# Moving the split activations of a two-block model by multiples of 64 bytes against the weights

**Profile.** One profiled execution on the slowest core, in us unless ns is written; L12 is line 12 of the kernel. 1 busy time (PEld: TensorE's weight loads), 2 busy tenths in 40 slices (PEclk: granted clock), 3 DMA queues, 4 the chain that ended last, 5 costly groups with the idle time before them and its releaser, 6 DMA issues. The chain is left out here.

```text
span 2074.6 us, 37951 instructions
## 1 busy us (share of the span) xinstructions
PE 2039.4 (98%) x14911; PEld 1891.6 (91%) x14911; DVE 1695.1 (82%) x2106; ACT 1223.3 (59%) x1535; POOL 481.8 (23%) x254
## 2 busy tenths in 40 slices
PE   9999999999999999999999999999999999999997
PEld 9999999999999999999999999999877777777775
DVE  6787868668677887868667767998799999999998
ACT  5335565654334444565654336444478888888886
POOL 4994000007941992000008920000000000000000
PEclk9999999999999999999999999999999999999999
DMA  9775554257765774544257754445669999999994
GB/s 267 270 253 182 164 162 148 97 170 236 253 225 184 257 258 161 177 151 160 82 173 244 262 173 146 129 142 177 240 262 370 370 375 367 372 367 369 368 373 189
DMA packets 239229, 483.74 MB, mean 233 GB/s; under 512 B 10644, under 2 KB 179008, under 8 KB 222752
## 3 DMA queue, kind: packets, MB, share of 16 engines
q1 hardware_dynamic: 227168, 444.11, 61.1%
q0 software_dynamic: 11360, 37.21, 5.4%
q10 hardware_dynamic: 608, 1.12, 0.2%
HBM read 481.31 MB, written 1.09 MB: 233 GB/s over the span
## 5 line engine op out<-in xcount | busy, mean ns | idle before, releaser
L821 PE MATMUL misc<-xhl,ring_low 128*128 128x256 f32 x1568 | 437.3, 279 | 0.0
L820 PE MATMUL misc<-xhl,high_b 128*128 128x256 f32 x1376 | 384.9, 280 | 0.0
L822 PE MATMUL misc<-xhl,high_b 128*128 128x256 f32 x1376 | 383.7, 279 | 0.0
L821 PEld LDWEIGHTS misc<-xhl,ring_low 128*128 128x128 f32 x1568 | 294.7, 188 | 0.8
L3305 DVE TENSOR_TENSOR ring_low<-ring,high_b 128x2048 fp32r<-128x2048 f32 x128 | 287.0, 2283 | 0.6 <-issue 0.6
L2566 DVE TENSOR_TENSOR ring_low<-ring,high_b 128x2048 fp32r<-128x2048 f32 x92 | 252.2, 2780 | 12.6 <-ACT high_b L1919 12.3
L820 PEld LDWEIGHTS misc<-xhl,high_b 128*128 128x128 f32 x1376 | 259.5, 189 | 0.9
L822 PEld LDWEIGHTS misc<-xhl,high_b 128*128 128x128 f32 x1376 | 260.0, 189 | 0.0
L2279 ACT ACTIVATE high_b<-ring 128x2048 fp32r<-128x2048 f32 x124 | 235.7, 1914 | 34.1 <-DMA ring<-in_w_dram 33.3
L1807 POOL TENSOR_SCALAR arena<-arena,cact 128x1024 f32<-128x1024 f32 x56 | 223.3, 3987 | 5.7 <-DMA arena<-in_w_ada_dram 2.4
L1951 ACT ACTIVATE misc<-arena 128x256 f32<-128x256 f32 x66 | 25.7, 389 | 309.4 <-DVE arena L2618 309.4
(11 more groups left out here) (494 smaller groups left out, 5559.1 us busy)
## 6 DMA issues: line engine op xcount, KB each, us to landing
ring<-in_w_dram SPq DMA_DIRECT2D x128, 1024.0 KB, 7.7
ring<-in_w_in_dram SPq DMA_DIRECT2D x72, 1024.0 KB, 5.4
ring_d<-in_w_dram SPq DMA_DIRECT2D x128, 512.0 KB, 4.9
ring<-in_ffn_w_gate_dram SPq DMA_DIRECT2D x44, 1024.0 KB, 5.4
ring<-in_ffn_w_up_dram SPq DMA_DIRECT2D x44, 1024.0 KB, 9.0
ring_d<-in_ffn_w_down_dram SPq DMA_DIRECT2D x88, 512.0 KB, 7.0
arena<-in_w_ada_dram POOLq DMA_DIRECT2D x48, 512.0 KB, 4.9
ring<-in_w_out_dram SPq DMA_DIRECT2D x20, 1024.0 KB, 4.9
```

The lines of the kernel that those rows point to most:

```text
L820: pe.matmul(dst, wh, ml, start=start, stop=False, **kw)
L821: pe.matmul(dst, wl, mh, start=False, stop=False, **kw)
L822: return pe.matmul(dst, wh, mh, start=False, stop=stop, **kw)
```

**Timings so far.**

| what | value |
|---|---|
| time, median of 3 runs | 2078.26 us (2073.81 to 2078.41) |
| span of the profiled execution | 2074.6 us |
| TensorE products busy | 2039.4 us (98%), 14,911 products |
| TensorE weight loads busy | 1891.6 us (91%) |
| VectorE busy | 1695.1 us (82%) |
| ScalarE busy | 1223.3 us (59%) |
| granted TensorE clock, by slice | 9 tenths or more in all 40 slices |

**Reference program.**

```python
def first_block(x, ...):
    for i in range(2):
        x = x + 0.5 * swiglu(rms_norm(x, ffn1_norm[i]), ffn1_w_gate[i], ffn1_w_up[i], ffn1_w_down[i])
        h = rms_norm(x, mix_norm[i])
        z, xbc, dt_raw, q, k, v = jnp.split(h @ w_in[i], splits, axis=-1)
        ...   # ssd_mixer(conv(xbc)) and dilated_attention(q, k, v)
        x = x + jnp.concatenate([y_ssd, y_att], axis=-1) @ w_out[i]
        x = x + 0.5 * swiglu(rms_norm(x, ffn2_norm[i]), ffn2_w_gate[i], ffn2_w_up[i], ffn2_w_down[i])
    return x

def swiglu(x, w_gate, w_up, w_down):      # 1024 -> 2816 -> 1024
    return (jax.nn.silu(x @ w_gate) * (x @ w_up)) @ w_down

def second_block(x, c, ...):
    ...   # a convolution and a gated linear attention, then a mixture of 32 experts, then a norm
```

**Patch.** The tiles of x get offsets of their own inside xhl, which has 128 spare floats. In stage u the first high tile begins at SHIFT_X[u] floats, the seven others follow behind a gap of 16 floats (64 bytes), and the low tiles repeat this 2,080 floats further on. An "even" pair is one whose weights and moving tile lie an even multiple of 64 bytes apart, an "odd" pair one at an odd multiple. Before, all tiles of x form odd pairs with the weights; after, the first tile (k = 0) forms even pairs and the seven others odd ones. The offset of the seven others goes from 0, 32, 0, 0, 32, 0 floats to 32, 64, 96, 64, 32, 96 floats in stages 0 to 5. Everything else is the change of `xh[:, k, :]` to `xh[k]`.

```diff
-SHIFT_X = {0: 0, 1: 32, 2: 0, 3: 0, 4: 32, 5: 0}
+SHIFT_X = {0: 16, 1: 48, 2: 80, 3: 48, 4: 16, 5: 80}
+GAP = 16
...
+        def apart(a, first, gap):
+            step = KD * SEQ + 2 * gap
+            return [[a[:, at:at + SEQ] for at in
+                     (first + i * step + k * SEQ + (gap if k else 0) for k in range(KD))] for i in range(2)]
+
-        rows_at = {u: halves_of(xhl, SHIFT_X[u], KD) for u in SHIFT_X}
+        rows_at = {u: apart(xhl, SHIFT_X[u], GAP) for u in SHIFT_X}
...
                     for k in range(KD):
                         mm = three(b[:, g * SEQ:(g + 1) * SEQ], high_part(n)[:, k, cs], low_part(n)[:, k, cs],
-                                   xh[:, k, :], xl[:, k, :], k == 0, k == KD - 1)
+                                   xh[k], xl[k], k == 0, k == KD - 1)
```

More of the change, by code:

```diff
@@ L891, in first_block @@
                         to = b[:, g * SEQ:(g + 1) * SEQ]
-                        pe.matmul(to, wh[:, k, :], xh[:, k, :], start=(k == 0 and g == 0), stop=False,
+                        pe.matmul(to, wh[:, k, :], xh[k], start=(k == 0 and g == 0), stop=False,
                                   skip_group_check=True)
-                        pe.matmul(to, wl[:, k, :], xh[:, k, :], start=False, stop=False, skip_group_check=True)
+                        pe.matmul(to, wl[:, k, :], xh[k], start=False, stop=False, skip_group_check=True)
                 for g, (wh, wl) in enumerate(parts):
@@ L897, in first_block @@
                         pe.wait_ge(xl_ready, before + k + 1)
-                        mm = pe.matmul(b[:, g * SEQ:(g + 1) * SEQ], wh[:, k, :], xl[:, k, :], start=False,
+                        mm = pe.matmul(b[:, g * SEQ:(g + 1) * SEQ], wh[:, k, :], xl[k], start=False,
                                        stop=(k == KD - 1), skip_group_check=True)
@@ L923, in products @@
                             ready(k // 2)
-                        mm = pe.matmul(to, w[:, k, cs], m[:, k, :], start=start and k == 0, stop=stop and k == KD - 1)
+                        mm = pe.matmul(to, w[:, k, cs], m[k], start=start and k == 0, stop=stop and k == KD - 1)
                     return mm
@@ L1095, in project @@
                     for k in range(KD):
-                        mm = three(to[:, t * BLK:(t + 1) * BLK], xh[:, k, ts], xl[:, k, ts],
+                        mm = three(to[:, t * BLK:(t + 1) * BLK], xh[k][:, ts], xl[k][:, ts],
                                    high_w_part(b)[:, k, :], low_part(n)[:, k, :], k == 0, k == KD - 1)
@@ L1116, in ssd_and_projections @@
                         for k in range(KD):
-                            mm = three(b[:, c * SEQ:(c + 1) * SEQ], wh[:, k, cs], wl[:, k, cs], xh[:, k, :], xl[:, k, :],
+                            mm = three(b[:, c * SEQ:(c + 1) * SEQ], wh[:, k, cs], wl[:, k, cs], xh[k], xl[k],
                                        k == 0, k == KD - 1)
@@ L1880, in rows_high @@
                         act.wait_ge(x_ready, PAIRS * (u - 1) + k // 2 + 1)
-                        act.mul(xh[:, k, :], xT[:, k, :], gain(k)).then_inc(xh_ready, 1)
+                        act.mul(xh[k], xT[:, k, :], gain(k)).then_inc(xh_ready, 1)
                     act.activation(squared, xT.rearrange("p k s -> p (k s)"), ACT.Square).then_inc(squares_in, 1)
@@ L1888, in rows_high @@
                         k = 2 * q + kk
-                        ins = act.mul(xh[:, k, :], b[:, kk * SEQ:(kk + 1) * SEQ], gain(k))
+                        ins = act.mul(xh[k], b[:, kk * SEQ:(kk + 1) * SEQ], gain(k))
                     ins.then_inc(xh_ready, 1)
@@ L2524, in rows_low @@
                         dve.wait_ge(xh_ready, tiles_before(u) + k + 1)
-                        dve.scalar_tensor_tensor(out=xl[:, k, :], in0=xT[:, k, :], scalar=gain(k),
-                                                 in1=xh[:, k, :].bitcast(F32), op0=ALU.mult, op1=ALU.subtract)\
+                        dve.scalar_tensor_tensor(out=xl[k], in0=xT[:, k, :], scalar=gain(k),
+                                                 in1=xh[k].bitcast(F32), op0=ALU.mult, op1=ALU.subtract)\
                             .then_inc(xl_ready, 1)
@@ L2537, in rows_low @@
                         k = 2 * q + kk
-                        ins = dve.scalar_tensor_tensor(out=xl[:, k, :], in0=b[:, kk * SEQ:(kk + 1) * SEQ],
-                                                       scalar=gain(k), in1=xh[:, k, :].bitcast(F32), op0=ALU.mult,
+                        ins = dve.scalar_tensor_tensor(out=xl[k], in0=b[:, kk * SEQ:(kk + 1) * SEQ],
+                                                       scalar=gain(k), in1=xh[k].bitcast(F32), op0=ALU.mult,
                                                        op1=ALU.subtract)
```

**Estimate beforehand.** TensorE, busy 98% of the span, was taken as the bound. Even pairs adding 1.1 us against a few microseconds' gain at best from new odd distances gave 2075 us, range 2050 to 2087 us.

**After the run.** The kernel now needs 0.52% more time.

The changed kernel takes 2086.55 us (median of 9 runs, 2083.2 to 2088.53), the kernel before 2074.35 us (median of 9 runs, 2068.7 to 2078.41): 12.2 us slower, a ratio of 1.0052 with a 95% interval of 1.0037 to 1.0067. The profiled executions differ by 2084.8 - 2074.6 = 10.2 us, at a granted clock of 0.997 after and 0.996 before.

A forecast was written before the change was run, and what follows sets the result against it.

The forecast's parts named there:

- TensorE bounds the kernel, and the time is the number of products times their pitch: Whole kernel: TensorE is busy 98% of the span, so time is products, 6,528 of x, times start-to-start distance, count unchanged.
- The x stages run at a pitch of 0.1178 us: Third of the six stages reading x: 27 products take 3.18 us, 0.1178 us each, taken as the x stages' own pitch.
- Even pairs are 1.3 ns dearer, 816 of them make 1.1 us: First feature tile in the x stages: 816 products at 1.3 ns extra add 1.1 us, nothing that can be measured.
- The new odd distances cost nothing and may gain a few microseconds: Other 5,712 products of x: 26 us gain if all reached the lower pitch; a few microseconds at best expected.
- The strongest way to the other side, 8.7 ns for each of 816 even products, 2085 us: First-tile products: even pairs carry the output projection groups' whole difference, adding 7.1 us; slower by over 0.3% had chance 0.24.

**Why the prediction was wrong.**

The main cause of the slowdown: products of x run at one of two paces, 0.1133 us from start to start (the short pitch) or 0.1177 us (the long one), and in the changed kernel the feed-forward stages no longer run their chains of x at the short one. Nearly every chain of 48 products takes 5.64 to 5.66 us in these stages of the changed kernel, even where the products just ahead of it ran at 0.1133 us; the kernel before ran parts of them at 5.44 us a chain. Its runs spread from 2067.49 to 2086.48 us (23 runs), and the changed kernel's nine runs (2083.2 to 2088.53 us) lie at the slow end of that.

How much the change costs depends on how many fast stretches an execution of the kernel before happens to hold: against two later samples of it, with medians of 2078.56 and 2076.68 us, the cost is 8.0 and 9.9 us and not 12.2. Between the two profiles the whole chains of the four feed-forward stages, with the products between them, account for 0.6 + 1.3 + 1.1 + 4.5 = 7.5 of the 10.2 us. The 4.5 us are those of the last stage, 166.0 us after and 161.5 before; in a second profile of the kernel before the same stage took 165.7 us.

By their times the two parts of the change don't add up. With the new distances and no even tile the kernel took 2081.33 us, a ratio to the kernel before of 1.0016 (0.9996 to 1.0036). With the even first tile, the old distances and another order of storage it took 2069.49 us, 0.9967 (0.9949 to 0.9985): faster. Together they take 2086.55 us, 1.0052. The traces tell the stages apart. In stage 3 (the seven others at 64 floats) the new distance alone left nine chains at 5.44 us, as before the change, and it took the even first tile to lose them. In stage 2 (the others at 96 floats) the new distance alone kept all 20 whole chains at 5.65 us or more, even behind down products at the short pitch, where the kernel before ran five at 5.44 us. The chains with the products between them took no longer for it (165.4 us, 165.6 before), as most of those down products were faster than before, and with the even tile they took 166.9 us. Stage 0 and the last stage don't tell the two parts apart: the kernel before ran each of them at the long pitch, wholly or for the most part, in at least one of its two profiles.

- *TensorE bounds the kernel, and the time is the number of products times their pitch.* Held: no product was added, and 7.4 of the 10.2 us between the two profiles are busy time of the three largest groups of products of x.
- *The x stages run at a pitch of 0.1178 us*, from 27 products in 3.18 us. This step failed. It took one stretch for the stage. The same loop of the kernel before ran at 5.44 / 48 = 0.1133 us a product 26 us earlier, until a wait of 0.44 us; the prediction read only behind the wait. A second profile of the same program ran the last stage at 5.66 us a chain where the first had 5.46. There was a fast pace to lose, and the prediction counted it only as one to be gained.
- *Even pairs are 1.3 ns dearer, 816 of them make 1.1 us.* The 1.3 ns was the mean of a group in which one product in three is odd. The size was low but of the right order: with all tiles even, a product took 5.75 / 48 = 0.1198 us, 2 ns above the long pitch, and the kernel 2093.69 us. What failed is the sum: it let a product's price depend on its own pair alone. One even tile in eight made the kernel faster in one arrangement and slower in another, and the products behind it changed their pace with it.
- *The new odd distances cost nothing and may gain a few microseconds.* Wrong as a step: by the time their part can't be told from none by itself, but the one of 96 floats took the chains of stage 2 out of the short pitch (5.65 us for 5.44), and no gain showed. With the even tile at the old distances a chain was back at the short pitch after 7 products, 5.48 us in all; in stage 2 of the changed kernel it never was.
- *The strongest way to the other side, 8.7 ns for each of 816 even products, 2085 us.* The time came out near it by luck, and so inside the stated range, which ends at 2087 us: all 6,528 products at that price would have added 57 us, and all tiles even added 15 us (2093.69 us, beside 2078.56 us for the kernel before on the same chip).

The Trainium skill, "TensorE: Matmul & The Clock Gate", section "Step-by-step: what each phase is for", says that TensorE reads SBUF through two independent ports, one for the moving operand and one for the weights, so that loading the next weights takes no bandwidth from the running product. From that one might conclude that the position of x against the weights doesn't matter. The runs here say otherwise, and the measurement decides: with nothing but addresses changed, the pitch was 0.1198 us with all pairs even, and 0.1133 or 0.1177 us with all pairs odd. The section "Back-to-back issue gap" of the same page of the Trainium skill gives N / 2.4 + 2.5 ns as the gap of an isolated product of N columns, by which an estimate for 256 columns is 109 ns; the shortest pitch held here over a chain, with a weight load for each product, is 113.3 ns.

What isn't shown: what happens inside TensorE when the pace changes, why some positions lose the short pitch and others find it again, what the order of storage does by itself, and the 2.7 us of the profiles' difference that lie outside those chains.

**What to carry to other kernels.**

Read the pitch of a dense stage at several places, on both sides of its waits, and in a second profile before taking it for a constant; where it has two values, ask which event moves it from one to the other, since a change of addresses is then worth what it does to the pace of whole chains and not a price per product. Effects of two position changes need not add up: try each alone and both together, and read each stage, since a run whose time shows nothing can still have lost the fast pace in one. A layout that brings the fast pace back in each chain was worth more here than one that holds it until the next wait.

**What the runs showed of the hardware that was not expected.**

- Two pitches for the same products of 256 columns at a granted clock of 0.996 (mean of the profile), the 2.4 GHz level: 0.1133 us, about 272 cycles of 2.4 GHz, and 0.1177 us. Either lasts over many chains. It changed behind a wait of 0.40 us to the short pitch and behind one of 0.44 us to the long one, and also where one product came 0.06 us late without a wait.
- The time of one program spreads: the kernel before over 19 us (2067.49 to 2086.48 us in 23 runs), the one with only the even first tile over 6.6 us (2068.21 to 2074.76 us in 10 runs). Two profiles of the kernel before, 5.0 us apart, differ by 3.7 us in their feed-forward chains; that the whole spread comes from there isn't shown.
- An even tile, though all tiles even are the slowest (0.1198 us a product), can bring the short pitch back: after 7 products of a chain where it lay 64 bytes above the others, after 9 where it lay 64 bytes below, at the old distances.
